# Rotary rows packed by DMA and rotated once for keys and once for queries, gates computed from raw tokens ahead of the first weight block

### Which function is being tuned?

```python
def mixer_in(x, pos, g_pre, w_in):
    z = rms_norm(x, g_pre) @ w_in
    u = z[..., :CONV_CH] * jax.nn.sigmoid(z[..., CONV_CH:c0])          # c0 = 1024
    q = rope(z[..., c0:c1].reshape(B, T, N_HEADS, HEAD_DIM), pos)      # 8 heads of 64
    kv = z[..., c1:c2].reshape(B, T, 6, N_KV, HEAD_DIM)                # k, v of three branches
    gates = jax.nn.sigmoid(z[..., c2:]).reshape(B, T, 3, N_KV, GQA_R)  # 24 columns
    return (u, q, rope(kv[:, :, 0], pos), kv[:, :, 1], rope(kv[:, :, 2], pos), kv[:, :, 3],
            rope(kv[:, :, 4], pos), kv[:, :, 5], gates)
# rope turns the first 16 of 64 dims: dim d (0..7) with its partner d + 8.
# Then: convolution of 31 taps over u, compressed / selected / window attention with q, k, v,
# gate_combine, output projection with two norms, squared-ReLU MLP.
```

### What does the change do?

Instead of seven rotations, the rows that turn are gathered by DMA: the eight rows `d` and the eight rows `d + 8` of the four slots of a tile array go to 32 partitions each, so that one array `ropeX` of 128x520 holds all the turning rows of the keys (later of the queries), `ropeY` holds the partners, and two packed tables hold cos and signed sin. VectorE turns the packed array in three operations, and four DMAs bring the rows back. The permutation matmuls (`rot`) are gone, and the swap of halves for the prompt's compression is done by DMA and not by a matmul. The gate columns are computed with raw tokens `xT` and weights scaled by the norm's gain, as 16 fp32 matmuls in four 32-column strips ahead of the first block; the norm's factor follows on GpSimd, and a summing matrix `gsel` adds the strips while it turns them. The compressed scores of the prompt and the new keys' scores move into the past's compression. The token tiles are turned in another order (`TURN`), and the taps of the convolution are dealt out differently.

```diff
...
+        ROPE_PARTS = [(half, g) for half in range(2) for g in range(G)]
+
+        def packed(t_, half, g):
+
+            return t_[half * HD + g * 32:half * HD + (g + 1) * 32, :]
+
+        def rotary(t_, half, g):
+
+            return t_[g * HD + half * 8:g * HD + half * 8 + 8, :, :]
...
+                if b == 4:
+                    for tab, c0 in ((cosP, C_COS), (sinP, C_SIN)):
+                        for half, g in ROPE_PARTS:
+                            sp.dma_start(packed(tab, half, g),
+                                         A["consts"][0:8, c0:c0 + T].unsqueeze(1).broadcast_to([8, 4, T]))\
+                                .then_inc(s_tab, 16)
+                if b == 10:
+                    sp.wait_ge(s_z, 2)
+                    for h in range(2):
+                        sp.dma_start(sw1[h * HD:(h + 1) * HD, :], zr[0][(1 - h) * HD:(2 - h) * HD, 0:TP])\
+                            .then_inc(s_sw, 16)
+                if b == 11:
+                    sp.wait_ge(s_z, 5)
+                    for half, g in ROPE_PARTS:
+                        sp.dma_start(packed(ropeX, half, g), rotary(kf, half, g)).then_inc(s_rx, 16)
+            sp.wait_ge(s_rp, 3)
+            for half, g in ROPE_PARTS:
+                sp.dma_start(rotary(kf, half, g), packed(ropeX, half, g)).then_inc(s_ro, 16)
+            sp.wait_ge(s_ro, 64)
+            sp.wait_ge(s_u, 3 * CT)
+            for h in range(2):
+                sp.dma_start(sg[h * HD:(h + 1) * HD, 0:TP], kf[(1 - h) * HD:(2 - h) * HD, 0, 0:TP]).then_inc(s_sw, 16)
+            sp.wait_ge(s_z, 10)
+            for half, g in ROPE_PARTS:
+                sp.dma_start(packed(ropeX, half, g), rotary(qT, half, g)).then_inc(s_rx, 16)
 
...
-            sp.wait_ge(s_gmm, 1)
+            sp.wait_ge(s_grp, N_Z)
             key_window(0)
             key_window(1)
+            sp.wait_ge(s_rp, 6)
+            for half, g in ROPE_PARTS:
+                sp.dma_start(rotary(qT, half, g), packed(ropeX, half, g)).then_inc(s_ro, 16)
...
+            pool.memset(wgs[:, KT * 24:KT * 24 + 8], 0.0).then_inc(s_wgs, 1)
+            pool.wait_ge(s_wg, 16)
+            pool.tensor_tensor(wgs[:, 0:KT * 24].rearrange("p (k c) -> p k c", k=KT),
+                               wg[:, :].rearrange("p (k c) -> p k c", k=KT),
+                               vec[:, V_GPRE:V_GPRE + KT].unsqueeze(2).broadcast_to([P, KT, 24]), ALU.mult)\
+                .then_inc(s_wgs, 1)
             pool.wait_ge(s_idx, 2)
             gather(0)
             gather(1)
-            pool.wait_ge(s_wg, 16)
-            pool.tensor_copy(wgH[:, :], wg[:, :]).then_inc(s_wgs, 1)
-            pool.wait_ge(s_wgs, 1)
-            pool.tensor_tensor(wgL[:, :], wg[:, :], wgH[:, :].bitcast(F32), ALU.subtract).then_inc(s_wgs, 1)
-            pool.wait_ge(s_gmm, 1)
+            pool.wait_ge(s_gt, 1)
+            pool.wait_ge(s_rinv, 1)
+            pool.tensor_tensor(gT[:, :], gT[:, :], rb[:, :], ALU.mult).then_inc(s_gts, 1)
+            pool.wait_ge(s_grp, N_Z)
...
             act.dma_start(pt_i[:, :], A["pt_rep"]).then_inc(s_pt, 16)
             act.dma_start(C(C_CI, 2), A["consts"][:, C_CI:C_CI + 2]).then_inc(s_pt, 16)
+            act.dma_start(wg[:, :], A["wgate"]).then_inc(s_wg, 16)
...
+            act.wait_ge(s_gmm, 1)
+            act.activation(gT[:, :].rearrange("p (a b) -> p a b", a=2), PA[:, :, 0:HT], ACT.Copy).then_inc(s_gt, 1)
             block_hi(B_IN + 1)
...
+            def partners(t_):
+
+                for half, g in ROPE_PARTS:
+                    act.dma_start(packed(ropeY, half, g), rotary(t_, 1 - half, g)).then_inc(s_ry, 16)
...
-                act.wait_ge(s_rope, 1)
+                act.wait_ge(s_ro, 64)
                 act.wait_ge(s_z, 2)
-                act.wait_ge(s_swp, 1)
-                for kv, own in enumerate((kf[0], zr[1])):
+                act.wait_ge(s_sw, 64)
+                for kv, (own, other) in enumerate(((kf[:, 0, :], sg), (zr[0], sw1))):
                     for jj in range(2):
                         h = slice(jj * HD, (jj + 1) * HD)
-                        for g, src in ((jj, own[h, 0:TP]), (1 - jj, PR[h, kv, :])):
+                        for g, src in ((jj, own[h, 0:TP]), (1 - jj, other[h, 0:TP])):
                             act.activation(XP[h, kv, :, g * 32:(g + 1) * 32],
                                            src.rearrange("p (c t j) -> p t c j", t=8, j=2)[:, :, :, jj], ACT.Copy)\
                                 .then_inc(s_xp, 1)
...
+                    if n == 6:
+                        act.wait_ge(s_gtt, 1)
+                        act.activation(gtok[:, 0:QT, :], PS[:, 0, 0:96].rearrange("p (t j) -> p t j", t=QT),
+                                       ACT.Sigmoid).then_inc(s_gtk, 1)
+                        act.activation(gtok[0:NS, QT, :], PS[0:NS, 0, 96:120], ACT.Sigmoid).then_inc(s_gtk, 1)
...
+                    dst = qT[:, z - 6, :] if z >= 6 else kf[:, z // 2, :] if z % 2 == 0 else zr[z // 2][:, :]
+                    act.activation(dst.rearrange("p (a b) -> p a b", a=2), PZ[n % 2][:, :, 0:HT],
                                    ACT.Copy, scale=(HD ** -0.5 if z >= 6 else 1.0)).then_inc(s_z, 1)
+                    if z == 4:
+                        act.wait_ge(s_z, 5)
+                        partners(kf)
+                    if z == 9:
+                        act.wait_ge(s_z, 10)
+                        act.wait_ge(s_rp, 3)
+                        partners(qT)
                     if n % 2 == 1:
                         block_hi((n + 7) // 2)
-                    if z == 2:
+                    if z == 1:
+                        act.wait_ge(s_tab, 16 * 8)
+                        act.activation(sinP[0:HD, :], sinP[0:HD, :], ACT.Copy, scale=-1.0).then_inc(s_neg, 1)
+                    if z in TURN:
+                        tok_evac(TURN[z])
+                        store_tok(TURN[z])
+                    if z == 7:
                         prompt_chunks()
-                    if z == 4:
-                        key_copies(0, 1)
-                    if z == 6:
...
             for kv in range(2):
-                conv_some(3 + kv)
+                conv_some(3)
+                if kv == 1:
...
-            def rope(z):
-
-                j = nrope[0]
-                nrope[0] += 1
-                dve.wait_ge(s_z, z + 1)
-                if j >= 1:
-                    dve.wait_ge(s_rope, j)
-                dve.tensor_tensor(t1[:, :], zr[z % 3][:, :], C(C_COS, T), ALU.mult).then_inc(s_t1, 1)
-                dve.wait_ge(s_rot, j + 1)
-                dve.tensor_tensor(t2[:, :].rearrange("p (a b) -> p a b", a=2), PR[:, :, 0:HT],
-                                  C(C_SIN, T).rearrange("p (a b) -> p a b", a=2), ALU.mult).then_inc(s_rot2, 1)
-                dve.wait_ge(s_t1, j + 1)
-                dve.wait_ge(s_rot2, j + 1)
-                if j < 3:
-                    if j == 2:
-                        dve.wait_ge(s_tok, 1)
-                        dve.wait_ge(s_xp, 8)
-                    dst = kf[j % 2][:, :]
-                else:
-                    dst = qT[:, j - 3, :]
-                dve.tensor_tensor(dst, t1[:, :], t2[:, :], ALU.add).then_inc(s_rope, 1)
+            def rope(pack):
+
+                dve.wait_ge(s_neg, 1)
+                dve.wait_ge(s_rx, 64 * (pack + 1))
+                dve.tensor_tensor(t1[:, :], ropeX[:, :], cosP[:, :], ALU.mult).then_inc(s_rp, 1)
+                dve.wait_ge(s_ry, 64 * (pack + 1))
+                dve.tensor_tensor(t2[:, :], ropeY[:, :], sinP[:, :], ALU.mult).then_inc(s_rp, 1)
+                dve.wait_ge(s_rp, 3 * pack + 2)
+                dve.tensor_tensor(ropeX[:, :], t1[:, :], t2[:, :], ALU.add).then_inc(s_rp, 1)
...
-                    if 1 <= z <= 10 and ROPE[z - 1]:
-                        rope(z - 1)
-                    if 2 <= z < 8:
-                        tok_evac_s(z - 2)
+                    if z in TURN:
+                        tok_evac_s(TURN[z])
                     if n % 2 == 1 and n < N_Z:
                         block_lo((n + 7) // 2)
-                    if z < 9:
-                        conv(CT - 1, 5)
-
-            dve.wait_ge(s_gtt, 1)
-            dve.tensor_copy(gtok[:, 0:QT, :], PS[:, 0, 0:96].rearrange("p (t j) -> p t j", t=QT)).then_inc(s_gtk, 1)
-            dve.tensor_copy(gtok[0:NS, QT, :], PS[0:NS, 0, 96:120]).then_inc(s_gtk, 1)
-
-
-            dve.wait_ge(s_rope, 7)
+                    if z == 6:
+                        conv(CT - 1, 3)
+                        rope(0)
+                        conv(CT - 1, 2)
+                    elif z < 10:
+                        conv(CT - 1, 6)
+
+            dve.wait_ge(s_gtk, 2)
             for kv in range(2):
-                conv_some(3 + kv)
+                conv_some(3)
+                if kv == 1:
+                    rope(1)
                 dve.wait_ge(s_pcm, kv + 1)
...
+            x_lo(0, 2)
+            x_lo(0, 3)
...
+            dve.wait_ge(s_ro, 128)
...
-            dve.wait_ge(s_cS, 1)
```

(241 more changed lines are left out.)

20 lines of the change are left out of this document (8 added, 12 removed).

### What did one profiled run look like?

The page is one execution under the profiler, slowest core; times in us unless marked ns, Lnnn a source line. Parts: engine busy times, 40 slices in busy tenths (PEclk is TensorE's granted clock), DMA queues, the critical chain, the costliest instruction groups (busy, mean ns, idle before and its releaser), DMA issues.

```text
span 763.7 us, 14920 instructions
## 1 busy us (share of the span) xinstructions
PE 738.2 (97%) x6227; PEld 695.6 (91%) x6227; DVE 466.6 (61%) x689; ACT 249.9 (33%) x457; POOL 316.8 (41%) x130
## 2 busy tenths in 40 slices
PE   8999999999999998999999999999999999999993
PEld 6999999888888765699999999999999999999992
DVE  5999989788859788822485344800036777633136
ACT  6422422234557787742433222100002122210021
POOL 1100000123201022004426577677676786686674
PEclk9999999999999999999999999999999999999997
DMA  9523330365733961102313212332212223223103
GB/s 358 183 108 111 124 113 16 99 215 188 255 111 104 314 19 56 56 2 78 144 56 136 86 59 107 138 141 106 110 60 107 88 77 110 83 83 110 56 1 112
DMA packets 25043, 85.51 MB, mean 112 GB/s; under 512 B 7217, under 2 KB 12897, under 8 KB 17761
## 3 DMA queue, kind: packets, MB, share of 16 engines
q1 hardware_dynamic: 17760, 62.13, 24.5%
q0 software_dynamic: 3456, 16.78, 6.5%
q10 hardware_dynamic: 3776, 5.89, 2.1%
HBM read 80.51 MB, written 8.47 MB: 116 GB/s over the span
## 4 chain that ended last, share of the span: by engine, by line
PE 88%; DVE 5%; ACT 3%; issue 1%; DMA 1%; SPq 0%; DVEq 0%; ACTq 0%
PE PA L1559 28%; PE PB L1559 28%; PE PB L1882 5%; PE PB L1570 2%; PE PA L1570 2%; PE PR L1985 2%; PE PR L1734 2%; PE PS L1755 1%; DVE smx L1365 1%; DMA wraw<-wblk_dram 1%; PE PS L2022 1%; ACT Pb L805 1%; PE PS L1959 1%; PE PA L1719 1%; PE PR L1661 1%
## 5 line engine op out<-in xcount | busy, mean ns | idle before, releaser
L440 POOL TENSOR_TENSOR wH<-wraw,zero 128x2048 fp32r<-128x2048 f32 x29 | 105.3, 3631 | 110.5 <-PE PB L1559 87.0
L443 POOL TENSOR_TENSOR wL<-wraw,wH 128x2048 fp32r<-128x2048 f32 x29 | 139.6, 4812 | 2.3
L1461 DVE TENSOR_TENSOR hL<-h,hH 128x520 f32 (+1 forms) x32 | 64.6, 2022 | 47.1 <-ACT hH L906 47.1
L904 ACT ACTIVATE h<-rl 128x520 f32<-128x520 f32 x32 | 20.4, 638 | 209.3 <-DVE rl L1456 208.6
L1022 DVE SCALAR_TENSOR_TENSOR yC<-uP,vec,yC 128x512 f32<-128x512 f32 (+1 forms) x135 | 84.2, 683 | 0.1
L1559 PE MATMUL PA<-hL,wH 128*128 128x260 f32 x240 | 67.7, 282 | 0.0
L1559 PE MATMUL PB<-hL,wH 128*128 128x260 f32 x240 | 67.7, 282 | 0.0
L1559 PE MATMUL PA<-hH,wL 128*128 128x260 f32 x240 | 67.7, 282 | 0.0
L1559 PE MATMUL PA<-hH,wH 128*128 128x260 f32 x240 | 67.7, 282 | 0.0
L1559 PE MATMUL PB<-hH,wH 128*128 128x260 f32 x240 | 67.7, 282 | 0.0
L1559 PE MATMUL PB<-hH,wL 128*128 128x260 f32 x240 | 67.7, 282 | 0.0
(11 more groups left out here) (517 smaller groups left out, 2276.9 us busy)
## 6 DMA issues: line engine op xcount, KB each, us to landing
wraw<-wblk_dram SPq DMA_DIRECT2D x46, 1024.0 KB, 4.8
xT<-x_fm_dram SPq DMA_DIRECT2D x4, 520.0 KB, 5.2
xT<-x_fm_dram SPq DMA_DIRECT2D x1, 2080.0 KB, 12.9
y_fm_dram<-xT SPq DMA_DIRECT2D x8, 260.0 KB
rkw<-cwk_dram SPq DMA_DIRECT2D x8, 256.0 KB, 2.6
s_win_dram<-cwk_dram ACTq DMA_DIRECT2D x1, 2044.0 KB
s_win_dram<-cwv_dram ACTq DMA_DIRECT2D x1, 2044.0 KB
p_rows_dram<-ktok ACTq DMA_DIRECT2D x4, 256.0 KB, 3.2
```

What stands on the lines that cost most here:

```text
L440: pool.tensor_tensor(wH[1 - s][:, :], wraw[s][:, :], zero[:, :].broadcast_to([P, BW]), ALU.add)\
L443: pool.tensor_tensor(wL[1 - s][:, :], wraw[s][:, :], wH[1 - s][:, :].bitcast(F32), ALU.subtract)\
L904: act.activation(h2[c % 2][:, :], rl[c % 2][:, :], ACT.Square).then_inc(s_h2, 1)
L1461: dve.tensor_tensor(lo, h2[c % 2][:, :], hi.bitcast(F32), ALU.subtract).then_inc(s_hl, 1)
```

### How fast was the old version?

| what | us |
|---|---|
| median of 3 runs | 767.74 (766.8 to 768.35) |
| the profiled execution, own time | 765.54 |
| its span in the profile | 763.7 |
| PE busy | 738.2 (97%) |
| DVE busy | 466.6 (61%) |
| ACT busy | 249.9 (33%) |
| granted TensorE clock, mean | 0.994 |

### Faster or slower?

Slower: a run takes 1.3% more time than it did.

The changed kernel takes 776.44 us (median of 4 runs, 776.18 to 776.72) against 767.27 us of the kernel before beside it (766.7 to 768.35): ratio 1.0126, 95% interval 1.0112 to 1.0139. It is slower by 9.2 us, where 6.3 us faster was forecast. The profiled execution took 776.72 us with a span of 774.9 us; that of the kernel before was one of its faster ones (765.54), so the two spans differ by 11.2 us.

The account below looks back on a forecast made before the run. The prediction took TensorE to bound the kernel in the input projection. Its terms, -13.6 + 1.8 + 1 + 4.5 = -6.3 us, gave a forecast of 761.4 us, between 755.5 and 767.

Parts of the forecast that it names:

- The work that leaves TensorE: Input projection: seven rotations of 0.88 us, the swap of 1.72 and gate columns of 5.70 go, 13.6 us less.
- The gates ahead of the first block: Before the first weight block: four rounds of gate strips, 2.1 us less the 0.27 us slack there, add 1.8 us.
- The keys' round trip: Packed key rows go by DMA, VectorE, DMA; TensorE needs them after the eighth z group; allowed 1 us more.
- The tail: After the last projection group: TensorE waits 6 us for VectorE, fewer taps later return 1 to 2; +4.5 in the sum.
- The other side: DMA round trips for keys and queries each hold TensorE some 6 us beyond the allowances: about 771 us; slower had chance 0.11.

### Why was the prediction wrong?

The prediction was 761.4 us, 755.5 to 767; measured were 776.44 us, 9.2 us slower than before.

**The main cause.** TensorE, which bounds this kernel, got new waits in two places, and in both because of what stands ahead in VectorE's program order. The first is before the turn of the first key tile: the key rows go by DMA to a packed array, through VectorE, and back, and VectorE came to them after nine taps of the convolution (a wait of 6.1 us, then a group at 7.94 us and not 5.75, at a lower granted clock). The second is in the tail, between the last projection group and the past's compression: the two biases that the prompt's compression needs stood on VectorE behind nine taps, three more taps and the rotation of the queries (waits of 6.2, 3.5 and 0.7 us). With the key rotation put ahead of the taps on VectorE the kernel took 768.23 us, 8.2 us less than the change as made. With 12 taps taken out from ahead of the tail's second bias (run later instead) it took 770.39 us, 6.1 us less. With both it took 762.93 us, 13.5 us less, and faster than the kernel before (ratio 0.9956). So the loss against the kernel before came from where the packed work and the taps stood in VectorE's program order; in the better order the packing leaves a gain of 3.7 us.

**The work that leaves TensorE: right.** The forecast said that 13.6 us of matmuls go: seven rotations, a swap and the gate columns. They are gone from the chain. Between the first weight block and the prompt's compression the kernel before took 123.8 us and the change 120.2, only 3.6 us less: 0.6 us of the rest went to the gates' longer turn, 6.1 to the wait for the keys, 2.2 to the slow group after it and 0.8 to the slow turn itself, which is nearly all of it. With both reorderings the stretch took 111.8 us, 12.0 less than before.

**The gates ahead of the first block: right.** 1.8 us were forecast, 2.1 us measured. The strips took 1.90 us. On the kernel before, the gates' part alone took 766.72 us against 766.67. In the one traced execution of it, 2.8 us above its median, the 5.7 us that it took off TensorE came back as the cost in front and as waits and lower clock in the tail, since VectorE's queue there had been hidden behind the gate matmuls.

**The keys' round trip: the step that failed first.** The forecast allowed 1 us, without working it out, for the way of the key rows by DMA, VectorE and DMA back; it cost 9.1 us (the wait of 6.1, the slow turn and the slow group). VectorE came to the rows only at 110.17 us, though their loads had been issued by 98.0, because a block's low part and nine taps stood ahead; with the rotation put ahead of the taps it ran at 103.87. Then the way back took 5.8 us, of which the four issues, one after another, took 2.9. The Trainium skill, "DMA: Bandwidth & Descriptors", section "Anatomy of one DMA — SWDGE (gpsimd) path", gives a transfer that GpSimd issues about 2.0 us of fixed cost besides its bytes at 436 GB/s, which for 65 KB makes an estimate of about 2.2 us. These transfers are issued by SP, and no run here shows one alone; the last of the four landed 3.6 us after its issue began, and this measurement decides.

**The tail: mis-sized.** The forecast allowed 6 us of waiting between the prompt's compression and the past's, less 1 to 2 us for taps that no longer run later. From the prompt's compression to the past's, the kernel before took 14.1 us, 3.8 of them scores that the change moves: 10.4 us. The change took 21.2 us. Counted on to the first key scores of the past, so that the moved scores lie in both, it is 33.4 us against 21.3, 12.1 us more, and after them 1.3 us came back, within the 1 to 2 forecast for fewer taps: 10.8 us where the forecast had 4.5. Two things were missed. The forecast took the start of the past's compression from a row at 153.33 us, which was its second group; it began at 149.92, so the base was 3.4 us too long. And it counted the twelve taps (8.9 us by the mean length of one; they overlap a little and took 8.1) but not the four transfers of query rows that ScalarE issues (3.58 us) ahead of the last weight block's high part, for which VectorE stood 5.43 us. With the taps out of the way and the keys early the stretch still took 15.8 us, 5.4 more than 10.4: the second bias then stood behind the query rows, which arrived 10.4 us after ScalarE wrote the last of them. No run moved the issues or the query rotation, so that rest is read from the traces and not shown by a run.

**The clock: not in the forecast.** After each wait the granted clock fell, to 0.70 and 0.79 in the two stretches of 10 us around the keys' wait and to 0.73 and 0.59 in the tail. In the tail a group of twelve matmuls took 2.56 us where 1.43 is usual. Where the wait for the keys was removed, the group after it ran at 5.75 us again, so this loss goes with the wait. Not settled is the last 1.9 us between the two spans, which arise after the past's compression: the changed kernel shows a clock of 0.66 from 265 to 275 us, the profiled execution of the kernel before shows 1.00 there, and three of the four other traces fall to between 0.69 and 0.83 from 255 to 265 us. No run isolated this. It need not belong to the change: the kernel before took 765.6 us in a run with a mean granted clock of 0.994 and 768.18 in one with 0.989.

**The other side.** The prediction named a way to a slower kernel: the round trips of the keys and of the queries each hold TensorE some 6 us beyond what the sum allowed, because the issuing queues run in program order and VectorE stands still at each packed rotation. It priced this at 771 us, though two times 6 us on top of 761.4 make 773.4. Round trips and program order were right; but VectorE did not stand still ahead of either rotation, it came to them late from the work ahead, and the tail waited for biases and not for rows. The chance of a slower kernel, 0.11, was too low, since the order of VectorE's queue could have been laid against TensorE's groups from the diff and the trace.

### What carries over to other kernels?

When matmul work on the bounding engine is replaced by a chain of DMA, VectorE, DMA, lay that chain out in time with every instruction that stands ahead of it in each engine's program order, the issues of the transfers too, and place its start a whole round trip ahead of the first reader: here, moving three operations ahead of the taps, to 8.8 us before the first reader, was worth 8.2 us. Work taken out of the bounding engine may have been cover for another engine's queue; its time is won only up to where that queue ends. And a wait costs more than its length if the clock falls behind it: the 6.1 us before the first key tile cost 3.0 us more in the turn and the group that followed.

### What did the runs show of the hardware?

A transfer of 32 rows of 2,080 bytes between partitions held its issuing engine for 0.67 to 1.9 us over the changed kernel and its variants, so four of them in a row took 2.9 to 5.6 us on SP and 3.6 to 4.3 us on ScalarE, which did nothing else meanwhile. After a wait of 6.1 us TensorE's next 48 projection matmuls took 7.94 us (7.39 in the kernel with the tail's taps moved, after the same wait) and the 48 after them 5.76. Sixteen fp32 matmuls of 260 columns, four 32-column strips side by side, took 1.90 us, where a rotation, two such matmuls over the full width, took 0.88 us.
